# Hybrid encoder layer on eight cores: row squares half a block further ahead, layer norm by pairs, spaced Fourier tiles, and H without a gap column

**Trace summary.** How to read it: one execution, slowest core, us unless ns; L and a number is a source line. 1 busy time by engine, 2 the same in 40 slices (tenths; PEclk the granted TensorE clock), 3 DMA queues, 4 the chain that set the end, 5 groups by cost and what they waited for, 6 DMA issues and landing times.

```text
span 882.5 us, 13277 instructions; the slowest of 8 cores (877.5 to 882.5 us)
## 1 busy us (share of the span) xinstructions
PE 830.1 (94%) x4336; PEld 419.0 (47%) x4336; DVE 574.8 (65%) x857; ACT 378.6 (43%) x761; POOL 258.7 (29%) x515
## 2 busy tenths in 40 slices
PE   4989898789999999989999999989999999999993
PEld 1445554354444554554444554554444554554441
DVE  1566464569886636659887556568886554558884
ACT  3344237442336446452336456443335545432331
POOL 0014203113443333212444224222344323312343
PEclk9899899899999999999999999999999999999997
DMA  8857447427784641608695533608496434004584
GB/s 262 268 191 254 164 134 201 136 58 229 239 296 134 191 139 53 191 9 279 195 270 204 172 100 111 187 6 286 155 290 224 144 94 145 1 1 143 171 266 184
DMA packets 44130, 149.51 MB, mean 169 GB/s; under 512 B 5440, under 2 KB 5728, under 8 KB 43936
## 3 DMA queue, kind: packets, MB, share of 16 engines
q1 hardware_dynamic: 34912, 115.37, 43.7%
q0 software_dynamic: 9152, 33.30, 9.5%
HBM read 115.06 MB, written 33.55 MB: 168 GB/s over the span
## 4 chain that ended last, share of the span: by engine, by line
PE 78%; issue 6%; DVE 5%; DMA 4%; POOL 3%; ACT 1%; SPq 1%; DVEq 0%; ACTq 0%; POOLq 0%
PE p_M L513 31%; PE p_M L674 25%; PE p_M L512 10%; PE p_M L593 5%; DMA s_T<-w_out 2%; PE p_M L657 2%; DMA s_E<-identf 1%; PE p_M L610 1%; DVE s_T L929 1%; PE p_M L568 1%; DVE s_T L928 1%; PE p_M L636 1%; PE p_M L545 1%; POOL s_stt L973 1%; POOL s_stt L984 1%
## 5 line engine op out<-in xcount | busy, mean ns | idle before, releaser
L513 PE MATMUL p_M<-s_H,s_wi 128*128 128x512 bf16 x1536 | 353.7, 385 | 1.4 <-DVE s_H L854 1.4
L513 PEld LDWEIGHTS p_M<-s_H,s_wi 128*128 128x128 bf16 x1536 | 150.5, 99 | 184.9 <-issue 10.0
L989 POOL TENSOR_TENSOR s_gu<-s_gu,s_sga 128x512 bf16<-128x512 bf16 x64 | 75.2, 1175 | 245.0 <-ACT s_sga L749 245.0
L782 ACT ACTIVATE s_gv<-p_M 128x512 f32<-128x512 f32 x128 | 75.3, 593 | 156.1 <-PE p_M L674 156.1
L674 PE MATMUL p_M<-s_wo,s_sgb 128*128 128x512 bf16 x512 | 120.9, 379 | 0.0
L674 PE MATMUL p_M<-s_wo,s_gu 128*128 128x512 bf16 x512 | 120.9, 379 | 0.0
L512 PE MATMUL p_M<-s_wi,s_H 128*128 128x512 bf16 x512 | 115.1, 383 | 6.0 <-ACT s_sga L749 4.9
L946 DVE TENSOR_TENSOR s_zt<-p_M,s_postg 128x512 f32<-128x512 f32 x128 | 82.4, 686 | 38.8 <-ACT s_gv L782 37.2
L854 DVE TENSOR_TENSOR s_H<-s_xt,p_M 128x1024 bf16<-128x1024 f32 x64 | 73.9, 1219 | 48.8 <-PE p_M L568 43.4
L884 DVE SCALAR_TENSOR_TENSOR p_M<-p_M,s_cols,s_cst 128x512 f32<-128x512 f32 x64 | 48.1, 751 | 70.8 <-PE p_M L610 70.7
L512 PEld LDWEIGHTS p_M<-s_wi,s_H 128*128 128x128 bf16 x512 | 49.8, 98 | 65.5 <-issue 8.8
(11 more groups left out here) (99 smaller groups left out, 874.3 us busy)
## 6 DMA issues: line engine op xcount, KB each, us to landing
s_xt<-xT SPq DMA_DIRECT2D x64, 512.0 KB, 7.0
s_xs<-x SPq DMA_DIRECT2D x56, 512.0 KB, 7.9
s_he<-x SPq DMA_DIRECT2D x24, 512.0 KB, 6.2
s_ho<-x SPq DMA_DIRECT2D x24, 512.0 KB, 5.8
out<-s_he POOLq DMA_DIRECT2D x24, 512.0 KB, 3.6
out<-s_ho POOLq DMA_DIRECT2D x23, 512.0 KB, 5.2
s_vn<-x SPq DMA_DIRECT2D x16, 512.0 KB, 6.1
out<-s_vn POOLq DMA_DIRECT2D x16, 512.0 KB, 5.2
```

The source lines that it names most:

```text
L513: return h.matmul(pm[:].rearrange("p (a c) -> p a c", a=2), lhsT=wi[:, k, c0 + 128 * j:c0 + 128 * (j + 1)], rhs=halves(Hn[:, k, :]), start ...
L782: h.activation(out=gv[j % 2][:], in_=pM[bank[kind, o, dh]][:], func=AF.Square, scale=1.0 / 32.0, accum_out=col(SSY, 2, o, dh))._wait_ge(mm ...
L989: h.tensor_tensor(out=gus, in0=gus, in1=sga[o % 2][:], op=ALU.mult)._wait_ge(sga_done, o + 1).then_inc(gm_done, 1)
```

**Timings so far.**

| | before |
|---|---|
| median of 3 runs (lowest, highest) | 885.45 us (883.07, 897.77) |
| profiled execution, its span | 884.04 us, 882.5 us |
| cores, their granted clock | 877.5 to 882.5 us, 0.979 to 0.987 |
| PE busy | 830.1 us, 94% |
| DVE, ACT, POOL busy | 65%, 43%, 29% |
| chain that ended last | PE 78%, issue 6%, DVE 5%, DMA 4%, POOL 3% |
| u, gb, ga matmuls (L513), x1536 | mean 385 ns |
| v matmuls (L512), x512 | mean 383 ns |
| output matmuls (L674), x1024 | mean 379 ns |
| fold, sum and difference (L872, L873), x16 each | mean 1226 and 1279 ns |
| layer norm on DVE: statistics, aggregate, normalise | mean 687, 182, 559 ns |
| DVE idle before the normalise, for POOL L984 | 59.4 us |
| H multiply (L854), x64 | mean 1219 ns |

**Reference program.**

```python
def reference(x, ...):                       # x: (32, 2048, 1024) float32
    h = rms_norm(x, pre_g)
    u_a, v_a, g_a, z_b, g_b = split(h @ w_in, 5)         # 512 columns each
    v = layer_norm(gelu(v_a))                # then mixed over chunks of 128 rows, 4 heads
    a = gelu(u_a) * (w_s @ v + b_s) * silu(g_a)
    f = fftn(z_b, axes=(sequence, channels of a group), norm="ortho").real   # 4 groups
    b = (f @ w_f + b_f) * silu(g_b)
    y = concat([a, b]) @ w_out
    return x + rms_norm(y, post_g)
```

**Patch.** The rows for a block are squared in two halves, the first in the middle of the block before the one that did it; the scales are worked out in a task of their own ("rp") on GpSimd; layer norm takes its statistics for two tiles and then normalises both; the DFT tiles stand apart in the list of tasks; in a sequence's last block the broadcast and H stand after 6 tasks instead of 9; H loses the gap column, so the fold handles 255 columns and the first one by itself; the output matmuls finish one half of 512 columns and then the other; the last two stores are split up otherwise.

```diff
+    after[7] = after[7] + [("rp", 2)]
     yield from run(mixed, after)
     yield from z(0) + z(1)
+    yield from some("x", 12, 13)
+    yield from some("xl", 14, 15)
...
             if m < N:
-                at[0] = [("x", 4 * m), ("x", 4 * m + 1), ("xl", 4 * m + 2), ("xl", 4 * m + 3)]
-                at[5] = [("x", 4 * m + 2), ("x", 4 * m + 3)]
-            loads = [("xt", m + 1), ("xl", 4 * m + 4), ("xl", 4 * m + 5)] if m + 1 < N else []
+                at[0] = [("x", 4 * m + 2), ("x", 4 * m + 3)]
+                at[2] = [("rp", m)]
+            if m + 1 < N:
+                at[0] += some("xl", 4 * m + 4, 4 * m + 5)
+                at[8] = some("x", 4 * m + 4, 4 * m + 5) + some("xl", 4 * m + 6, 4 * m + 7)
+            loads = [("xt", m + 1)] if m + 1 < N else []
...
-                tasks += t[0] + gb[0:1] + t[1] + gb[1:3] + t[2] + gb[3:4] + t[3] + ga[0:1] + t[4] + ga[1:3] + [("B", 16 * b + g) for g in range(4)] + ga[3:4] + gate
+                tasks += t[0] + gb[0:1] + t[1] + gb[1:2] + t[2] + gb[2:3] + t[3] + gb[3:4] + t[4] + ga[0:3] + [("B", 16 * b + g) for g in range(4)] + ga[3:4] + gate
                 if m < N:
-                    at[3] = at.pop(5)
-                    at[8] = [("rb", m)] + four("h", m)
-                    at[15] = loads
+                    at[5] = [("rb", m)] + four("h", m)
+                    at[9] = loads
...
-        H = [sb(f"H{i}", [128, 8, 514], BF16) for i in range(2)]
+        H = [sb(f"H{i}", [128, 8, 512], BF16) for i in range(2)]
...
-                return h.matmul(pm[:].rearrange("p (a c) -> p a c", a=2), lhsT=wi[:, k, c0 + 128 * j:c0 + 128 * (j + 1)],
-                                rhs=halves(Hn[:, k, :]), start=k == 0, stop=k == 7)
+                return h.matmul(pm[:], lhsT=wi[:, k, c0 + 128 * j:c0 + 128 * (j + 1)], rhs=Hn[:, k, :], start=k == 0, stop=k == 7)
...
-                    for e in range(8):
-                        lhsT = gu[:, e, ts] if e < 4 else sgb[:, e - 4, ts]
-                        for dh in range(2):
+                    for dh in range(2):
+                        for e in range(8):
+                            lhsT = gu[:, e, ts] if e < 4 else sgb[:, e - 4, ts]
                             m = h.matmul(pM[bank[kind, o, dh]][:], lhsT=lhsT, rhs=wo[:, e, dh * 512:(dh + 1) * 512], start=e == 0, stop=e == 7)
...
-                    m.then_inc(mm["wf"], 1)
+                        m.then_inc(mm["wf"], 1)
...
                 h.bn_aggr(out=stt[:, MV + o % 8 * 2:MV + o % 8 * 2 + 2], in_=bns)._wait_ge(bns_done, o + 1).then_inc(mv_done, 1)
+                if o % 2 == 1:
+                    normalise(o - 1)
+                    normalise(o)
+
+            def normalise(o):
...
-                    h.tensor_tensor(out=he[:, :, fs], in0=Hn[:, :, 0:256], in1=Hn[:, :, 256:512], op=ALU.add)._wait_ge(carry_done, o + 1).then_inc(fold_done, 1)
-                    h.tensor_tensor(out=ho[:, :, fs], in0=Hn[:, :, 0:256], in1=Hn[:, :, 256:512], op=ALU.subtract).then_inc(fold_done, 1)
+                    f0 = fs.start
+                    for t, op in ((he, ALU.add), (ho, ALU.subtract)):
+                        h.tensor_tensor(out=t[:, :, f0 + 1:f0 + 256], in0=Hn[:, :, 1:256], in1=Hn[:, :, 256:511], op=op).then_inc(fold_done, 1)
+                        if blk == 0:
+                            h.tensor_copy(out=t[:, :, f0:f0 + 1], in_=Hn[:, :, 0:1]).then_inc(fold_done, 1)
+                        else:
+                            h.tensor_tensor(out=t[:, :, f0:f0 + 1], in0=Hn[:, :, 0:1], in1=H[(o - 1) % 2][:, :, 511:512], op=op).then_inc(fold_done, 1)
...
-                elif kind == "rb" and o >= 2:
+                elif kind == "rp":
                     ss, tx, rx = (slice(c + 4 * (o % 2), c + 4 * (o % 2) + 4) for c in (SSX, TX, RX))
...
                 elif kind == "wf":
-                    h.tensor_tensor(out=col(SY, 1, o), in0=col(SSY, 2, o, 0), in1=col(SSY, 2, o, 1), op=ALU.add
-                                    )._wait_ge(sqy_done, 2 * o + 2).then_inc(sy_done, 1)
-                    h.tensor_tensor(out=col(TY, 1, o), in0=col(SY, 1, o), in1=c_eps, op=ALU.add)._wait_ge(sy_done, o + 1).then_inc(ty_done, 1)
+                    h.tensor_tensor(out=col(SY, 1, o), in0=col(SSY, 2, o, 0), in1=c_eps, op=ALU.add
+                                    )._wait_ge(sqy_done, 2 * o + 1).then_inc(sy_done, 1)
+                    h.wait_ge(sy_done, o + 1)
+                    h.tensor_tensor(out=col(TY, 1, o), in0=col(SY, 1, o), in1=col(SSY, 2, o, 1), op=ALU.add)._wait_ge(sqy_done, 2 * o + 2).then_inc(ty_done, 1)
```

More of the change, by code:

```diff
@@ L159, in steps @@
         for p in range(16):
+            if p == 15 and b == NB - 1:
+                yield ("wb", 16 * b + 14)
             yield ("wf", 16 * b + p)
-            if p >= 1:
+            if p >= 1 and (p < 15 or b < NB - 1):
                 yield ("wb", 16 * b + p - 1)
@@ L331, in build_program @@
         st_out = [sem(f"st_out{i}") for i in range(N_XR)]
-        st_last = sem("st_last")
+        st_last = [sem(f"st_last{i}") for i in range(3)]
         c_set, wsb_done, cst_done, wb_done, wi_done, wia_done, wz_done, wo_done, tz_done = (
@@ L339, in build_program @@
         sqd_done, sqs_done, r_done = sem("sqd_done"), sem("sqs_done"), sem("r_done")
-        sq_done, xe_done, xp_done, rh_done, rl_done, h_done, carry_done, fold_done = (
-            sem("sq_done"), sem("xe_done"), sem("xp_done"), sem("rh_done"), sem("rl_done"), sem("h_done"), sem("carry_done"), sem("fold_done"))
+        sq_done, xe_done, xp_done, rh_done, rl_done, h_done, fold_done = (
+            sem("sq_done"), sem("xe_done"), sem("xp_done"), sem("rh_done"), sem("rl_done"), sem("h_done"), sem("fold_done"))
         zO_done, zA_done, zB_done, zN_done = sem("zO_done"), sem("zA_done"), sem("zB_done"), sem("zN_done")
@@ L406, in z_rows @@
             return t.rearrange("p h (j c) -> p h j c", j=4)
-        def halves(ap):
-            return ap.rearrange("p (a c) -> p a c", a=2)[:, :, 0:256]
         def quarter(t, g, q):
@@ L492, in _ @@
             o = 16 * NB - 1
+            i = out_chunk(14)
+            h.dma_start(out=out_h[NB - 1, i * 128:(i + 1) * 128, :], in_=xr[14 % N_XR])._wait_ge(fin_done, o).then_inc(st_last[2], 16)
             i = out_chunk(15)
-            h.dma_start(out=out_h[NB - 1, i * 128:(i + 1) * 128, 0:512], in_=xr[15 % N_XR][:, 0:512])._wait_ge(fin_done, o + 1).then_inc(st_last, 16)
+            h.dma_start(out=out_h[NB - 1, i * 128:(i + 1) * 128, 0:512], in_=xr[15 % N_XR][:, 0:512])._wait_ge(fin_done, o + 1).then_inc(st_last[0], 16)
         @block.tensor
@@ L510, in projection @@
                 if kind == "v":
-                    t0 = 128 * j if j < 2 else 257 + 128 * (j - 2)
+                    t0 = 128 * j
                     return h.matmul(pm[:], lhsT=Hn[:, k, t0:t0 + 128], rhs=wi[:, k, c0:c0 + 512], start=k == 0, stop=k == 7)
-                return h.matmul(pm[:].rearrange("p (a c) -> p a c", a=2), lhsT=wi[:, k, c0 + 128 * j:c0 + 128 * (j + 1)],
-                                rhs=halves(Hn[:, k, :]), start=k == 0, stop=k == 7)
+                return h.matmul(pm[:], lhsT=wi[:, k, c0 + 128 * j:c0 + 128 * (j + 1)], rhs=Hn[:, k, :], start=k == 0, stop=k == 7)
             for kind, o in order:
@@ L594, in _ @@
                             if k == 0 and f is he:
-                                m._wait_ge(fold_done, 2 * o + 2 if kind == "zO" else 4 * o + 4)
+                                m._wait_ge(fold_done, 4 * o + 4 if kind == "zO" else 8 * o + 8)
                     m.then_inc(mm[kind], 1)
@@ L601, in _ @@
                     for k in range(8):
-                        m = h.matmul(pz[:, :, 63:128], lhsT=H[1][:, k, 385:513], rhs=wiz[:, k, :, 63:128], start=k == 0, stop=k == 7)
+                        m = h.matmul(pz[:, :, 63:128], lhsT=H[1][:, k, 384:512], rhs=wiz[:, k, :, 63:128], start=k == 0, stop=k == 7)
                     m.then_inc(mm["zN"], 1)
@@ L732, in _ @@
                     if b >= 1 and blk == 0 and e == 0:
-                        h.wait_ge(mm["wf"], 16 * b)
+                        h.wait_ge(mm["wf"], 32 * b)
                     h.activation(out=gu[:, e, blk * 512:(blk + 1) * 512], in_=pM[bank[kind, o, 0]][:], func=AF.Gelu
@@ L778, in _ @@
                         if o >= 8 and dh == 0:
-                            h.wait_ge(sy_done, o - 7)
+                            h.wait_ge(ty_done, o - 7)
                         if o % 16 == 0 and dh == 0:
@@ L782, in _ @@
                         h.activation(out=gv[j % 2][:], in_=pM[bank[kind, o, dh]][:], func=AF.Square, scale=1.0 / 32.0, accum_out=col(SSY, 2, o, dh)
-                                     )._wait_ge(mm["wf"], o + 1).then_inc(sqy_done, 1)
+                                     )._wait_ge(mm["wf"], 2 * o + dh + 1).then_inc(sqy_done, 1)
+            o = 16 * NB - 1
+            s, i = 15 % N_XR, out_chunk(15)
```

(21 more changed lines are left out.)

**Forecast.** TensorE was taken to bound the kernel, busy 94% of the span. Gains of 17.0 us less 7.5 lost made 9.5 us, from 885.45 to 876; the prediction was 875.5 us, range 866 to 885.

**Outcome.** Run time went up by 0.73%.

| | before | after |
|---|---|---|
| median of 13 executions | 884.8 us | 890.91 us |
| ratio (95% interval) | 1 | 1.0073 (1.0062 to 1.0084) |
| profiled execution, its span | 884.04, 882.5 us | 889.12, 887.6 us |
| spans of the cores | 877.5 to 882.5 us | 879.0 to 887.6 us |
| granted clock of the cores | 0.979 to 0.987 | 0.972 to 0.979 |

The kernel is 0.7% slower; 866 to 885 us had been forecast.

The account below looks back on a forecast made before the run.

Parts of the forecast that it names:

- some 4 us instead of 2.5: Last block of a sequence: TensorE's wait for the row scales, broadcast after 6 tasks; up to 6 us at half fold pace.
- 3 x 2.5 = 7.5 us lost: Last blocks of three sequences: loss from asking for the row-scale broadcast after 6 tasks instead of 9.
- the wait for T: Fourier tiles waiting for T: 2.9 us gained, since they are spaced and H is multiplied before them.
- Gained: 9.6 from two freed waits: Row-scale broadcast: squaring earlier and a separate scales task free the first wait and the third block's.
- The first freed wait: First broadcast wait for the row scales: 2.9 us plus about 2.6 of slow matmuls behind it, to be freed.
- The wait in the third block: Broadcast wait for the row scales in the third block: 2.6 us plus about 1.5, to be freed.
- H without the gap: Matmuls reading H: 215.6 ns each instead of 217.7 without the gap, times 1536, 3.2 us gained.
- From TensorE's last matmul to the end: Kernel's end: about 1.3 us gained, as one half is evicted while the other is multiplied.
- The feared case: Fold at half pace, TensorE waiting 8 us more per last block, clock lost elsewhere: about 905 us; slower given 0.05.

**Why the prediction was wrong.**

**The main cause.** In the last block of sequences 1 to 3 the change asks for the broadcast of the next block's row scales after 6 tasks, while GpSimd makes them only behind the layer norm of the third v tile. TensorE then stands for 4.2 us (3.8 to 4.7 in sequence 1) and runs at 1.2 GHz for some us after. With the broadcast and the multiplication into H put back to 9 tasks the changed kernel took 870.71 us instead of 890.91, ratio to before 0.9859; with the scales made ahead of the layer norm and the broadcast left after 6 tasks it took 870.46 and 873.78 us. So some 19 to 20 us of the changed kernel lie there (2.1% by the ratios), and the rest of the change is a gain of 1.4%.

**Right: the wait's cause and length.** The prediction followed the fold, the statistics, GpSimd's work and the scales and came to a wait of "some 4 us instead of 2.5". It was 4.21 us in sequences 2 and 3 on all cores. That the order of the layer norm matters to it holds too: with layer norm tile by tile the wait was 5.5 us. In sequence 1 the step doesn't hold: there the wait had been 4.4 us on five of the eight cores before the change, and it stayed about that.

**Failed step: "3 x 2.5 = 7.5 us lost".** 1.5 us of each 2.5 are the longer wait; the prediction doesn't say what the other 1 us is for, and it names no slow stretch behind the longer wait that the shorter one didn't have. There was one. The granted clock by stretch (window and its length in us, PE busy and matmuls, clock as a share of 2.4 GHz, DMA share, GB/s), core 0 before, inside and right behind its 2.50 us wait:

```profile
378.00:380.00 2.00, 0.00 (x0) 1.00 0.00 0
380.20:383.00 2.80, 2.80 (x31) 1.00 0.00 0
```

and core 0 after, inside and behind its 4.21 us wait:

```profile
374.50:378.00 3.50, 0.00 (x0) 0.78 0.01 2
378.30:382.00 3.70, 3.70 (x15) 0.50 0.00 0
```

Behind the wait of 2.5 us the clock stayed at 2.4 GHz in 15 of 16 cases (sequences 2 and 3, eight cores); behind 4.2 us it was at 1.2 GHz in 16 of 16. The one case before was that of the slowest core, whose broadcast behind the 2.51 us took 1.01 us and not 0.61; it is the row that the prediction read. A last block that never waits takes 43.2 us; before it took 47.0 (2.5 of wait, 0.73 for T, the sum and difference of the Fourier tiles, and H's gap), after 49.9 and 49.0, which is 4.2 of wait and 1.6 to 2.5 of slow clock. Against before, the three last blocks lost 4.4 + 2.9 + 2.0 = 9.3 us net. The forecast for the same was 4.4: 7.5, less the wait for T (3 x 0.73) and the gap (3 x 0.3). Without those two gains the term measures 9.3 + 3.1 = 12.4 us where 7.5 was forecast: 7.0 instead of 5.0 in sequences 2 and 3, and 5.4 instead of 2.5 in sequence 1. The 5.4 aren't a longer wait for the scales: the v projection waited some 2.2 us more for ScalarE (medians), and 13.4 us of the block ran at 1.2 GHz where it had been 3.4.

**Failed step: "Gained: 9.6 from two freed waits".** Against the sum this is the larger miss, 8.5 us where the last blocks missed by 4.9; put back, the last blocks give more, since the kernel before lost time in them too. The two waits did go, but at the start of the last block of sequence 1 only 154.0 - 152.9 = 1.1 us were left of it (medians over the cores), the gap's gain included. Other waits took their place.

The first freed wait, with its slow stretch, was read from the slowest core, which was the exception. There the broadcast took 1.01 us and the 24 matmuls behind it 7.93 us; on each of the other seven it was 0.61 and 5.41 us, as on core 0:

```profile
100.50 0.61 PE L568 MATMUL p_M<-s_ident,s_rhl 128*128 128x128 bf16 x8 [2.89 <-POOL s_rhl L979]
100.95 5.41 PE L513 MATMUL p_M<-s_H,s_wi 128*128 128x512 bf16 x24
```

So the price of 5.5 us was nearer 3 on the others. The wait in the third block went the other way: 2.58 us on the slowest core (the 2.51 that the prediction gives for it is that of the second sequence's last block), 2.7 to 3.5 on the others, with the broadcast at 1.01 us on six of the eight.

What ate the gain lies in ScalarE's queue, in which the earlier squares stand ahead of what TensorE needs next. The cast of the mixing matrices came late and the first mixing waited 2.9 to 4.6 us for it on the cores; with the cast put ahead of the squares this wait vanished and the kernel took 885.72 us instead of 890.91 (ratios to before 1.0031 and 1.0073). A block later the mixing waits 1.1 to 4.8 us for ScalarE's activation of gb, and 0.5 to 1.1 us for that of z. On core 6 ScalarE itself stood idle for a transfer of w_out, and the activation of gb stood behind the copy (L755) that waited for it; in the kernel before gb was done on this core at 143.9 us:

```profile
152.64 1.06 ACT L755 ACTIVATE s_wo<-s_T 128x1024 bf16<-128x1024 f32 x1 [7.04 <-DMA s_T<-w_out]
153.61 1.07 ACT L748 ACTIVATE s_sgb<-p_M 128x512 bf16<-128x512 f32 x2
```

ScalarE's copies waited 12.2 us in all for w_out on this core before and 25.8 after; over the cores it was 12.2 to 20.0 and 20.0 to 25.8. That the squares or the rows fetched for them brought this about is argued from the order of tasks; no run took it apart.

**Right, small terms.** H without the gap: three plain blocks fell from 96.6 to 95.8 us, 0.8 us in 288 matmuls or 2.8 ns each; a row of 32 such matmuls on core 0 fell from 7.15 to 7.07 us, 2.5 ns each. Times 1536 that is 3.8 to 4.3 us where 3.2 was forecast. Without the gap the pace is (7.07 - 0.17)/32 = 215.6 ns, 0.17 us being what one record's mean (385 ns) has beyond the pace. This agrees with the Trainium skill's "TensorE: Matmul & The Clock Gate", section "Wait — 56ns, not 53.3ns?", which states 215.7 ns from start to start for 512 columns. The wait for T went (0.73 us in each of four blocks, 2.9 in all, as forecast). From TensorE's last matmul to the end it took 882.5 - 868.9 = 13.6 us on the slowest core before and 887.6 - 875.9 = 11.7 after: 1.9 us won, 1.3 forecast. The last stores were split up otherwise too, and which of the two did it wasn't tested.

**The feared case didn't come.** The prediction's way to a slower kernel was a fold at half pace that makes TensorE wait 8 us more in each last block and slows other blocks too. The fold at odd columns kept its pace (1.22 us, below), and the plain blocks of sequences 2 to 4 got 0.8 us faster.

Of the sum, then: 9.6 came in as about 1, 7.5 as 12.4, and the small gains as forecast or a little better. By the medians over the cores this adds up to 2.3 us slower: 9.3 lost in three last blocks, less 1.1 up to the first of them, 2.4 in nine plain blocks, 1.2 in the last block of sequence 4 and 2.3 at the end. On the slowest core the result is 5.1 us slower in the profiled executions and 6 by the timed medians, where 9.5 faster had been forecast. The cores lie further apart than before (879.0 to 887.6 us against 877.5 to 882.5); why wasn't taken apart.

**What to carry to other kernels.**

When a consumer is moved earlier, move the whole chain that feeds it, and look in each engine's own queue for what stands in front of it: here the sums were ready 5.9 us before the matmul asked, and the scales waited behind a layer norm that had nothing to do with them. A producer put ahead in time also pushes back what the same engine owes others (3.7 us up to the third block for two squares in front of a cast). Price a wait of TensorE on all cores, and a longer wait not in proportion: 1.7 us more of it cost 3 to 4 us a time, because it brought the slow clock with it.

**What the runs showed of the hardware.**

- In sequences 2 and 3 the slow clock came with 4.2 us waits always (16 of 16) and with 2.5 us waits seldom (1 of 16). The length doesn't settle it alone: in the kernel before it came behind 1 of 8 waits of 2.9 us in the second block, and behind 7 of 8 waits of 2.6 to 3.5 us in the third. With layer norm tile by tile, where the wait was 5.5 us, the last block took 50.8 us, 5.5 of wait and 2.1 of slow clock.
- A moving operand in two runs of 256 columns with a column between them cost 2 to 3 ns more per matmul of 512 columns than one run. A row of 32 on core 0 took 7.15 us before and 7.07 after.
- VectorE's sum and difference of bf16, with the output and one source at an odd column, ran as fast as at even ones. The groups of the kernel after (operation, shapes, count, busy us, mean ns):

```profile
L886 DVE TENSOR_TENSOR s_he<-s_H 128x2040 bf16<-128x2040 bf16 x16 | 19.6, 1223 | 0.2 <-DVE s_wi L820 0.2
L886 DVE TENSOR_TENSOR s_ho<-s_H 128x2040 bf16<-128x2040 bf16 x16 | 19.5, 1221 | 0.0
...
L890 DVE TENSOR_TENSOR s_ho<-s_H 128x8 bf16<-128x8 bf16 x12 | 3.2, 264 | 0.0
```

  Before it was 1226 and 1279 ns for 2048 elements, so nothing was lost, and the single columns cost 0.26 us each on average (0.18 us in the timeline above). The Trainium skill's "Vector Engine (DVE) Microarchitecture Reference", section "5.1 Performance modes — why throughput varies by op and dtype", says that 4-byte alignment makes no difference for two sources; the trace agrees. The Trainium skill's "VectorE: DVE Perf Modes", section "Mode 2×_1P — pack two bf16 into one 32-bit read", asks for 4-byte alignment; here the measurement decides against it.
